# Probabilities of two attention groups and the memory queries turned by DMA instead of TensorE

### What does this kernel compute?

```python
x = x + 0.5 * swiglu(rms_norm(x, norm_ffn1[l]), w_ffn1_in[l], w_ffn1_out[l])
h = rms_norm(x, norm_mix[l])
proj = h @ w_in        # q, k, v of moba and fox, pool_u, mem_q, gate_logits
q_a, k_a = rotary(rms_norm(q_a)), rotary(rms_norm(k_a))
o_a = softmax(q_a @ k_a.T / 8, causal) @ v_a                 # moba: one block of 256 keys here
o_b = multiscale_pool(pool_u)
o_c = softmax(rms_norm(q_c) @ rms_norm(k_c).T / 8 + forget, causal) @ v_c      # fox
o_m = softmax(rms_norm(mem_q) @ rms_norm(k_m).T / 128**0.5) @ v_m              # memory
y = einsum('bsnc,ncd->bsnd', stack([o_a, o_b, o_c, o_m]), w_branch)
x = x + sum(sigmoid(gates) * y) @ w_out
x = x + 0.5 * swiglu(rms_norm(x, norm_ffn2[l]), w_ffn2_in[l], w_ffn2_out[l])
```

### Which lines change?

Per layer, the memory queries are written as planes by GpSimd (`QM_ROWS`, a fifth row job), turned by DMA behind the load of step gate (1, 1), put together by GpSimd and then scaled by ScalarE; TensorE's 8 transposes for them go. The step in which TensorE takes the scores of group 0 stays, the middle of step y (1, 0). The probabilities of groups 2 and 4 are taken apart by ScalarE in the middle of the step after their exponentials, turned by two DMA transposes behind the loads of y (3, 1) and y (2, 0), and put together by GpSimd (`merged`); TensorE's 12 transposes for each go, and their value products move to later steps. In the opening the first weight rows are loaded from SP instead of ACT's queue, the first gains from ACT's queue instead of GpSimd's, and VectorE rounds the first weight rows before the fourth column piece instead of after it.

```diff
-        ("PE", _step_of("gate", (1, 0), 1), END, 0), ("ACT", _step_of("gate", (1, 0), 1), END, 0),
+        ("ACT", _step_of("gate", (1, 0), 1), END, 0),
...
-ROWS_BEHIND = {_step_of("qm", None, 1): 0, _step_of("qc"): 1, _step_of("gate", (3, 1), 1): 2, _step_of("gate", (0, 0), 1): 3}
+ROWS_BEHIND = {_step_of("qm", None, 1): 0, _step_of("gate", (1, 1)): 1, _step_of("qc"): 2, _step_of("gate", (3, 1), 1): 3, _step_of("gate", (0, 0), 1): 4}
...
-BY_DMA, BY_PE = (0, 1), (2, 3, 4, 5)
+BY_DMA, BY_PLANES, BY_PE = (0, 1), (2, 4), (3, 5)
+PLANES_BEHIND = {_step_of("y", (3, 1)): 2, _step_of("y", (2, 0)): 4}
...
     (0, _step_of("y", (1, 0)), _step_of("qa"), None, _step_of("gate", (1, 1), 1)),
     (1, _step_of("gate", (1, 1), 1), _step_of("y", (1, 1)), None, _step_of("qc")),
-    (2, _step_of("gate", (3, 0)), _step_of("gate", (3, 0), 1), _step_of("y", (3, 0)), _step_of("kc")),
+    (2, _step_of("gate", (3, 0)), _step_of("gate", (3, 0), 1), None, _step_of("gate", (3, 1), 1)),
...
-    (4, _step_of("gate", (0, 0)), _step_of("gate", (0, 0), 1), _step_of("y", (0, 0)), _step_of("gate", (0, 1))),
+    (4, _step_of("gate", (0, 0)), _step_of("gate", (0, 0), 1), None, _step_of("y", (0, 1))),
...
-    if g not in BY_DMA:
+    if g in BY_PLANES:
+        TASKS.setdefault(("ACT", exps + 1, MIDDLE), []).append(("planes", g))
+    if g in BY_PE:
...
# SP, first_loads: rows 0 and 1 both from SP (rows 0 were issued by ACT)
-                sp.dma_start(raw_unit(0, 0)[:, 1:2, :], rows(1, 1)).then_inc(first_rows[1], 16)
+                for kc in range(2):
+                    sp.dma_start(raw_unit(0, 0)[:, kc:kc + 1, :], rows(kc, 1)).then_inc(first_rows[kc], 16)
...
+                    if m in PLANES_BEHIND:
+                        g = PLANES_BEHIND[m]
+                        sp.wait_ge(head_planes.sem, head_planes.at(L, BY_PLANES.index(g) + 1))
+                        for h in range(2):
+                            sp.dma_start_transpose(planes_out(g)[h].rearrange("p (b s) -> p b s", s=P),
+                                                   pT_flat.bitcast(U16)[:, 1536 * h:1536 * (h + 1)]).then_inc(head_turned.sem, 16)
...
# ACT, qkT of the memory queries
-                    if arg == MEM:
-                        act.wait_ge(qkT_ps.sem, qkT_ps.at(L, 1))
-                        for b in range(2):
-                            last = act.activation(qkT_buf[:, MEM % 2, 0, 2 * b:2 * b + 2, :],
-                                                  bank[4 + b][:, :].rearrange("p (c t) -> p c t", c=2), ACT.Copy,
-                                                  scale=gain(L, HEAD_AT + 2))
...
+                    job, at = (QM_ROWS, 2) if arg == MEM else (QC_ROWS, 0)
+                    act.wait_ge(rows_merged.sem, rows_merged.at(L, job + 1))
+                    columns = qkT_buf[:, arg % 2, 0]
+                    act.activation(columns, columns, ACT.Copy, scale=gain(L, HEAD_AT + at)).then_inc(qT_ready[arg].sem, 1)
...
+                elif stage == "planes":
+                    act.wait_ge(pv_ready.sem, pv_ready.at(L, arg))
+                    act.wait_ge(probs_ready.sem, probs_ready.at(L, arg + 1))
+                    for h in range(2):
+                        last = act.activation(pT_flat.bitcast(U16)[:, 1536 * h:1536 * (h + 1)],
+                                              halves_of(probs[:, None, :])[:, h, 0, :], ACT.Copy)
+                    last.then_inc(head_planes.sem, 1)
...
# ACT queue and GpSimd, opening: the first gains
-            act.dma_start(first_piece(None, 0), w1i_d[0, 0:P, 0:GROUP]).then_inc(first_rows[0], 16)
+            act.dma_start(gains[:, 0, 0:KC], gains_d[:, 0, 0:KC]).then_inc(first_gains, 16)
...
-            pool.dma_start(gains[:, 0, 0:KC], gains_d[:, 0, 0:KC]).then_inc(first_gains, 16)
...
+            def merged(L, g):
+
+                at = BY_PLANES.index(g)
+                pool.wait_ge(head_turned.sem, head_turned.at(L, 32 * (at + 1)))
+                for h in range(2):
+                    blocks = planes_out(g)[h].rearrange("p (odd q s) -> p odd q s", odd=2, q=6)
+                    for b, block_of in ((0, slice(0, 2)), (1, slice(2, 6, 2)), (2, slice(3, 6, 2))):
+                        words = pT[:, b, :].bitcast(U16).rearrange("p (j odd s h) -> p h odd j s", j=2, odd=2, h=2)
+                        last = pool.tensor_copy(words[:, h], blocks[:, :, block_of, :])
+                last.then_inc(head_merged.sem, 1)
...
                 turn_rows(L, KMEM_ROWS, kmem[:, :, :], qkT_buf[:, MEM % 2, 1])
+                pool.wait_ge(taken_dve.sem, taken_dve.at(L, release("qm")))
+                turn_rows(L, QM_ROWS, qk[:, 0], qkT_buf[:, MEM % 2, 0])
                 turned(L, 0)
...
                 turn_rows(L, QC_ROWS, qk[:, 0], qkT_buf[:, FOX % 2, 0])
+                merged(L, 2)
...
                 turn_rows(L, KC_ROWS, qk[:, 1], qkT_buf[:, FOX % 2, 1])
+                merged(L, 4)
...
# DVE, opening
-            first_columns(0)
+            first_columns(range(3))
             dve.wait_ge(first_rows[0], 16)
             dve.tensor_copy(first_piece(0, 0), first_piece(None, 0)).then_inc(first_hi, 1)
+            first_columns(range(3, 4))
```

More of the change, by code:

```diff
@@ L176 @@
     _plan("share", g, exps, dve=START)
-    if g not in BY_DMA:
+    if g in BY_PLANES:
+        TASKS.setdefault(("ACT", exps + 1, MIDDLE), []).append(("planes", g))
+    if g in BY_PE:
         _plan("probsT", g, turned, pe=MIDDLE if g == 5 else END, act=START if g == 5 else EARLY, dve=START if g == 5 else EARLY)
     _plan("values", g, summed, pe=MIDDLE if g == 5 else END, act=START if g == 5 else EARLY,
-          dve=START if g in (1, 2, 5) else EARLY)
+          dve=START if g in (1, 5) else EARLY)
 SPLITS = ["pooled", "mixed", "o0", "o1", "o2", "z0", "z1"]
@@ L341, in build @@
         squares = tally("squares", 2 * len(NORMED))
-        qkT_ps = tally("qkT_ps", 2)
+        qkT_ps = tally("qkT_ps", 1)
         qT_ready = [tally(f"qT_ready{br}", 1) for br in range(3)]
         kT_ready = [tally(f"kT_ready{br}", 1) for br in range(3)]
-        rows_planes = tally("rows_planes", 4)
-        rows_turned = tally("rows_turned", 16 * 4)
-        rows_merged = tally("rows_merged", 4)
+        rows_planes = tally("rows_planes", 5)
+        rows_turned = tally("rows_turned", 16 * 5)
+        rows_merged = tally("rows_merged", 5)
         scores_ready = tally("scores_ready", 6)
@@ L353, in build @@
         pT_merged = tally("pT_merged", len(BY_DMA))
+        head_planes = tally("head_planes", len(BY_PLANES))
+        head_turned = tally("head_turned", 32 * len(BY_PLANES))
+        head_merged = tally("head_merged", len(BY_PLANES))
         pT_ps = tally("pT_ps", len(BY_PE))
@@ L409, in plane_words @@
             return NT * 512
-        KMEM_ROWS, QA_ROWS, QC_ROWS, KC_ROWS = range(4)
+        KMEM_ROWS, QM_ROWS, QA_ROWS, QC_ROWS, KC_ROWS = range(5)
         def row_planes(job):
@@ L422, in planes_of, with planes_out @@
             return pT_flat[:, 0:plane_words(g)].bitcast(U16)
+        def planes_out(g):
+            homes = [kmem[:, :, :], qkT_buf[:, FOX % 2, 1]] if g // 2 == MOBA else [qkT_buf[:, MOBA % 2, i] for i in range(2)]
+            return [words.rearrange("p t c -> p (t c)")[:, 0:768].bitcast(U16) for words in homes]
         def first_bank(kc):
@@ L771, in task @@
                 elif stage == "qkT":
-                    if arg == MOBA:
-                        pe.wait_ge(rotated.sem, rotated.at(L, 2))
-                    if arg == MEM:
[L776 to L780, removed]
+                    pe.wait_ge(rotated.sem, rotated.at(L, 2))
+                    attended(L, 2)
                     for c in range(BC):
@@ L783, in task @@
                             at = (c % 2) * SEQ + t * P
-                            mm = pe.transpose(bank[4 + 2 * i + c // 2][:, at:at + P], qk[:, i, t, c * P:(c + 1) * P], ident)
+                            mm = pe.transpose(bank[6 + c // 2][:, at:at + P], qk[:, 1, t, c * P:(c + 1) * P], ident)
                     mm.then_inc(qkT_ps.sem, 1)
@@ L790, in task @@
                     if arg >= 2:
-                        attended(L, arg)
+                        attended(L, arg - 1 if arg - 1 in BY_PLANES else arg)
                     if arg:
@@ L820, in task @@
                         pe.wait_ge(pT_merged.sem, pT_merged.at(L, BY_DMA.index(arg) + 1))
+                    elif arg in BY_PLANES:
+                        pe.wait_ge(head_merged.sem, head_merged.at(L, BY_PLANES.index(arg) + 1))
+                        pe.wait_ge(max_ready.sem, max_ready.at(L, arg + 2))
                     else:
@@ L1239, in serve @@
                             act.wait_ge(rows_planes.sem, rows_planes.at(L, QA_ROWS + 1))
-                        elif kind in ("qa", "kc"):
-                            act.wait_ge(qkT_ps.sem, qkT_ps.at(L, 1 if kind == "qa" else 2))
+                        elif kind == "qa":
+                            act.wait_ge(rows_planes.sem, rows_planes.at(L, QM_ROWS + 1))
```

(12 more changed lines are left out.)

### What did one profiled run look like?

How to read it: one execution, slowest core, us unless ns; L and a number is a source line. 1 busy time by engine, 2 the same in 40 slices (tenths; PEclk the granted TensorE clock), 3 DMA queues, 4 the chain that set the end, 5 groups by cost and what they waited for, 6 DMA issues and landing times.

```text
span 1330.3 us, 15825 instructions
## 1 busy us (share of the span) xinstructions
PE 1324.3 (100%) x6140; PEld 1095.3 (82%) x6140; DVE 930.7 (70%) x1182; ACT 681.0 (51%) x952; POOL 260.8 (20%) x257
## 2 busy tenths in 40 slices
PE   9999999999999999999999999999999999999999
PEld 7888888888888888888888888888888888888887
DVE  5666777789897675666475664787999876665653
ACT  5444465554655455454355454556546545544442
POOL 0323312033120002333003230020522100033220
PEclk9999999999999999999999999999999999999999
DMA  8877566568554547776557675555665645477671
GB/s 312 245 231 220 163 233 203 194 174 269 175 175 158 190 129 253 211 229 214 190 190 222 207 228 191 196 164 182 210 222 174 205 159 190 164 222 223 213 214 64
DMA packets 192698, 266.34 MB, mean 200 GB/s; under 512 B 81504, under 2 KB 91248, under 8 KB 192624
## 3 DMA queue, kind: packets, MB, share of 16 engines
q1 hardware_dynamic: 191408, 261.84, 62.4%
q0 software_dynamic: 928, 3.17, 0.7%
q10 hardware_dynamic: 288, 0.33, 0.1%
HBM read 245.37 MB, written 1.06 MB: 185 GB/s over the span
## 4 chain that ended last, share of the span: by engine, by line
PE 97%; DVE 2%; ACT 0%; DMA 0%; issue 0%; SPq 0%; ACTq 0%; DVEq 0%
PE psum L678 24%; PE psum L938 22%; PE psum L705 21%; PE psum L686 12%; PE psum L943 11%; PE psum L896 1%; PE psum L815 1%; PE psum L799 1%; PE psum L834 1%; PE psum L900 1%; PE psum L804 1%; DVE ring_lo L1409 0%; PE psum L633 0%; PE psum L843 0%; DMA x<-in_x 0%; PE psum L881 0%
## 5 line engine op out<-in xcount | busy, mean ns | idle before, releaser
L1409 DVE TENSOR_TENSOR ring_lo<-raw,ring_hi 128x1024 fp32r<-128x1024 f32 x459 | 594.7, 1310 | 318.5 <-ACT ring_hi L1009 316.7
L1009 ACT ACTIVATE ring_hi<-raw 128x1024 fp32r<-128x1024 f32 x463 | 481.2, 1048 | 566.1 <-PE psum L686 235.9
L678 PE MATMUL psum<-ring_hi,hT 128*128 128x512 f32 x1408 | 348.2, 390 | 0.2 <-DVE ring_hi L1849 0.2
L678 PEld LDWEIGHTS psum<-ring_hi,hT 128*128 128x128 f32 x1408 | 264.4, 188 | 55.1 <-DVE ring_hi L1849 0.5
L938 PE MATMUL psum<-ring_hi,hT 128*128 128x512 f32 x960 | 240.7, 393 | 0.0
L938 PEld LDWEIGHTS psum<-ring_hi,hT 128*128 128x128 f32 x960 | 178.3, 188 | 38.1 <-ACT ring_hi L1009 0.7
L686 PE MATMUL psum<-ring_lo,hT 128*128 128x512 f32 x704 | 188.6, 390 | 0.0
L1310 POOL COPY planes<-gate 128x1024 uint16<-128x1024 uint16 (+1 forms) x48 | 67.9, 1444 | 534.2 <-DVE gate L1483 534.2
L686 PEld LDWEIGHTS psum<-ring_lo,hT 128*128 128x128 f32 x704 | 132.0, 188 | 27.2
L943 PE MATMUL psum<-ring_lo,hT 128*128 128x512 f32 x480 | 128.4, 390 | 0.0
L705 PE MATMUL psum<-ring_hi,act_hi 128*128 128x512 f32 x352 | 110.5, 390 | 0.0
(11 more groups left out here) (194 smaller groups left out, 1154.6 us busy)
## 6 DMA issues: line engine op xcount, KB each, us to landing
raw<-in_w_ffn_in SPq DMA_DIRECT2D x78, 1024.0 KB, 5.2
raw<-in_w_in SPq DMA_DIRECT2D x64, 1024.0 KB, 5.2
raw<-in_w_ffn_out SPq DMA_DIRECT2D x44, 1024.0 KB, 5.0
raw<-in_w_branch SPq DMA_DIRECT2D x16, 1024.0 KB, 5.1
raw<-in_w_ffn_in SPq DMA_DIRECT2D x19, 512.0 KB, 5.0
raw<-in_w_mem_kv SPq DMA_DIRECT2D x8, 1024.0 KB, 5.2
raw<-in_w_out SPq DMA_DIRECT2D x8, 1024.0 KB, 4.9
forget<-negc_rows POOLq DMA_DIRECT2D x2, 1024.0 KB, 7.8
```

Source lines behind the costliest of these rows:

```text
L678: pe.matmul(outs[t][:, :], hT[part][:, kc, t * P:(t + 1) * P], w[0][:, kc - first, :], start=kc == 0 and part == 0, stop=False)
L1009: act.activation(unit_out(0, step, k), view, ACT.Copy).then_inc(hi_done.sem, 1)
L1409: dve.tensor_tensor(unit_out(1, step, k), view, unit_out(0, step, k).bitcast(F32), ALU.subtract)\
```

### How fast was the old version?

| what | value |
|---|---|
| time, median of 3 executions | 1331.98 us (1331.53 to 1332.44) |
| profiled execution: its time, its span | 1332.22 us, 1330.3 us |
| PE busy | 1324.3 us (100%) |
| DVE, ACT, POOL busy | 930.7 us (70%), 681.0 us (51%), 260.8 us (20%) |
| PE's share of the chain that ended last | 97% |
| PE's waits for other engines, in total | 2.9 us, 2.5 of them in the opening |
| granted TensorE clock, mean | 1.0 of full speed |

### What was expected?

TensorE, busy for the whole span, was taken as the bound: 1332 us, less 8 of transposes, plus 19 of waiting for queries and 2 more, gives 1345. Predicted was 1344 us, with 8 chances in 10 for 1335 to 1351.

### What happened to the run time?

Run time went up by 0.97%.

| | before | after |
|---|---|---|
| time, median | 1331.76 us (1331.49 to 1332.44, 4 runs) | 1344.77 us (1343.39 to 1346.05, 4 runs) |
| profiled execution: its time, its span | 1332.22 us, 1330.3 us | 1345.27 us, 1343.5 us |
| PE busy | 1324.3 us | 1321.4 us |
| granted TensorE clock, mean | 1.0 | 0.995 |

The ratio after to before is 1.0097 (95% interval 1.0079 to 1.0114): the change costs 13 us.

A forecast was written before the change was run, and what follows sets the result against it.

The forecast's parts named there:

- The saved work: TensorE, both layers: the transposes of probabilities (5.95 us) and memory queries (2.1 us) go, about 8 us less.
- The wait: TensorE at the scores of group 0: stands still about 9.6 us in each layer, 19 us in both.
- a road of 17.6 us: Memory queries, VectorE's last write to scaled: planes 3.9, turned halves 8, merge 4.6, scaling 1.1 us, from the fox keys.
- Nothing gives it back: Wait at the scores of group 0: ScalarE and VectorE stand in it too, so its 19 us stay in full.
- Groups 2 and 4: Their probability transposes go, 5.95 us less; group 4's merge may come late, 0 to 3 us a layer, 1 counted.
- the late merge: Group 4's merge of probabilities may come just late, 0 to 3 us a layer, of which 1 was counted.
- Group 2's slack: Group 2 has some 7 us of slack behind its later value step.
- The opening: The changed first loads and rounding: the opening moves by less than half a microsecond.
- The sum: Whole kernel: 1332 - 8 + 19 + 2 = 1345 us.
- The strongest case against the forecast: Quicker GpSimd and DMA bring queries within 2 us of the scores' place: 1328 us; faster by over 0.2% had 0.09.

### Why was the prediction right in its time and partly wrong in its terms?

The main cause is the one forecast. With the memory queries turned by DMA and the scores of group 0 left where they stood, TensorE waits 6.5 us for the queries in each layer, and the kernel takes 1344.77 us; with the queries alone turned by TensorE again it took 1328.21 us, and with the DMA kept but the scores some 8 us of work later it took 1329.34 us. The loss sits at that place, and the traffic by itself does not make it. Nor did moving the queries to DMA gain anything with the scores later: with them on TensorE and the scores in their old place the kernel was 1.1 us faster.

- **The saved work, forecast as 8 us.** Right: the groups of transposes shrank by 5.9 and 2.1 us of PE's busy time.
- **The wait, forecast as 9.6 us a layer from a road of 17.6 us.** Too long: the road took 14.5 us and the wait 6.5 us. The steps, taken over from the turn of the fox keys in the first layer, fitted for the planes (3.9 forecast, 3.95 measured) and the scaling (1.1 and 1.15), and were too long for the landing (8 and 6.5) and the merge (4.6 and 2.75). The same turn in the second layer of the kernel before, which the forecast didn't use, was nearer, 6.5 us for the landing and 3.2 for the merge:

```profile
1027.38 3.88 POOL L1358 COPY pool_in<-qk 128x1024 uint16<-128x1024 uint16 x2 [17.21 <-DVE probs L1690]
...
1037.78 3.23 POOL L1365 COPY qkT<-prodT 128x512 uint16<-128x512 uint16 x4 [6.52 <-DMA prodT<-pool_in]
```

With these the road adds up to 14.7 us and the wait to 6.7. The merge is short partly because of the wait itself: VectorE stands still in it too, and each copy took 0.69 us instead of 1.16. With the scores moved later, and VectorE busy for 3.06 us of it, the same merge took 4.04 us.
- **"Nothing gives it back" was right, but the wait also takes more than itself.** This term was missing. After standing still TensorE worked at 0.50 of its clock for some 5 us, and the stretch from these scores to those of group 2 grew by 2.65 and 2.17 us in the two layers. With the wait filled with products that nobody reads, the clock stayed at 1.00 and that stretch was 2.5 and 2.25 us shorter. The Trainium skill, "TensorE: Matmul & The Clock Gate", Part 1, says that an array found idle drops to 1.2 GHz and returns to 2.4 GHz after work; the trace agrees, with 0.50 behind the wait and 1.00 ahead of it.
- **Groups 2 and 4, taken as a full gain less about 1 us a layer.** Their 5.95 us of transposes brought about 2.4 us: the kernel with the opening and these groups changed took 1328.21 us, that with the opening alone 1330.64. The forecast looked at the late merge only (0.7 us in one layer of the changed kernel), and not at what the transposes had covered: the 1.0 us a layer until ScalarE has read the gate out of the banks. That is read from the traces; no kernel was run with the gate read sooner. In the kernel of 1328.21 us the gate (1.6 us) and the merge (0.9) make up 2.5 of the 3.5 us that are missing, and the rest was not traced. Group 2's slack was there: its merge ended at 365.0 us, and its values began at 373.7.
- **The opening, forecast within half a microsecond.** Too small: it brought 1.6 us. By itself on the kernel before it took 1330.64 us against 1332.23.
- **The sum.** Forecast were 8 us less and 19 and 2 more; measured were 8.0 less, 13.0 more in the wait, 4.8 in the slow clock, 1.4 less in the opening, and the 4.7 that are left of the 13.1 us between the spans are small new waits and gaps, most of them (4.1) in groups 2 and 4. That the total of 1344 came so near to 1344.77 is luck: a wait 6 us too long stands in for 4.8 us of clock and the lost gains of the two groups.

The strongest case against the forecast, queries within 2 us of the scores' place, did not come: even with the faster steps they were 6.5 us late.

### What carries over to other kernels?

When work moves off the engine that sets the time, move its consumer along with the new latency: count the road from the last write of the producer, step by step, to the place where the bound engine takes it. A row of another matrix is a good first price for such a step, but look for it in every layer, and at what the neighbouring engines did in that row. On a bound TensorE add the stretch at half clock to a wait like this one (6.5 us here; behind the waits of 1.0 and 2.4 us that were left in the kernel with the filled wait the clock was 1.00), and ask for each piece taken out which other engine's work it was covering.

### What did the runs show that was not expected?

GpSimd's copies depend on what VectorE does at the time. The windows of the changed kernel for the merge of the queries (first) and the two halves of the merge of group 2 (second and third), with the window, its length, the busy us and instructions of PE, PE's weight loads, DVE, ACT and POOL, then granted clock, DMA share and GB/s:

```profile
262.70:265.50 2.80, 0.00 (x0) 0.00 (x0) 0.00 (x0) 0.00 (x0) 2.75 (x4) 0.95 0.99 336
359.60:363.00 3.40, 3.40 (x20) 2.75 (x17) 3.40 (x4) 0.00 (x1) 3.38 (x4) 1.00 0.87 308
363.00:365.10 2.10, 2.10 (x11) 1.75 (x10) 2.06 (x3) 2.03 (x3) 2.03 (x3) 1.00 0.88 300
```

Four copies took 2.75 us with VectorE idle. Of the six of group 2, all of the same 128x512 form, three took 3.35 us while VectorE did remainders and score sums, and three 2.14 us while it was just as busy, but mostly with maxima. It is not the tiles that were copied: in the kernel whose wait was filled with products VectorE came to its maxima sooner, and there the first three took 2.11 us, beside score sums and maxima, and the last three 3.17, mostly beside remainders. Nor is it TensorE: with the wait filled and VectorE idle the queries' merge took 2.80 us. The Trainium skill, "SBUF — State Buffer", section "Who interferes with whom", says that a VectorE instruction with two inputs in SBUF contends with GpSimd's reads, and that a reduction doesn't; these windows agree, with 1.12 us a copy in the one with the remainders and 0.71 us in the one with the maxima.

The same transpose of the queries landed after 6.4 to 8.0 us in the traces, and that alone moved the start of the scores by 1.6 us in one layer of the kernel with the filled wait. The cause of this spread stays open.
